# A hybrid decoder layer on eight cores: later weight DMAs in a chain, and a finer interleaving of the stages

## The chip, the cores and the metric

The kernel runs on all 8 cores of one Trainium2 chip, every core with its own share of the batch and no exchange between them. The metric is the device time of the slowest core, in microseconds. Engine names are those of the profile: PE (TensorE; PEld is its weight loads), DVE (VectorE), ACT (ScalarE), POOL (GpSimd), SP (SyncE, which only issues DMAs here).

## What is computed

One step of a one-layer decoder. The normalised input goes through one wide projection, and a gated linear attention (GLA) branch and a Mamba-2 (SSD) branch run on its slices. Their outputs are merged by two sigmoid gates and go through one output projection.

```python
hn = rmsnorm(x, norm_g)
proj = hn @ w_in                       # 1024 -> 4888
q, k, v, g, a_lr, z, xbc, dt_raw, gate_a, gate_b = split(proj)
log_a = log_sigmoid(a_lr @ w_a2 + b_a2) / 16
o, S_new = gla_recurrence(q * 64**-0.5, k, v, log_a, S0)      # chunked scan
o = rmsnorm(o) * silu(g)
xbc = silu(causal_conv(xbc))           # width 4
dt = softplus(dt_raw + dt_bias)
y, h_new = ssd_recurrence(xs, dt, -exp(a_log), B, C, h0)      # chunked scan
y = rmsnorm((y + d_skip * xs) * silu(z))
merged = sigmoid(gate_a) * (o @ w_br_gla) + sigmoid(gate_b) * (y @ w_br_ssd)
out = rmsnorm(x + merged @ w_out)
```

It is run for a prompt group (8 sequences of 2048 tokens, one for each core) and for a sample group (128 single tokens, 16 for each core).

## The kernel before

**Program order.** A small planner (class Prog) records operations in the order in which the Python code names them; each goes to the end of its engine's list, and waits on semaphores for what it reads and overwrites (by names of tiles, such as "tg" or "pt"). Every engine then works through its own list in that order, a DMA issue included: a DMA that waits holds all that stands behind it on the engine that issues it. So the order in which the generators below are advanced is the order of the work on every engine.

**Supersteps.** The 2048 tokens are handled as 8 supersteps of 256 (two chunks of 128). A superstep s has a stage 1a (lines 477 to 542: normalise x, transpose it into xnT, project the low-rank gate, dt, K and Q), a stage 1b (545 to 577: six column groups of the convolution, x0 to x5, then four of the gate G and four of Z), a stage 2 (579 to 738: both recurrences, chunk by chunk) and a stage 3 (740 to 775: eight column groups m0 to m7 of the merge, then the output rows of the two chunks, ti0 and ti1). Stages 1a and 1b of superstep 0 run alone; after that, lines 811 to 816 run stage 2 of s interleaved with stage 1a of s + 1, and stage 3 of s with stage 1b of s + 1. The last superstep has nothing to interleave. Then follows the sample phase (line 846), which the change leaves alone.

**Steps.** The stages are generators, and a step is what lies between two yields. In stage 2 each chunk has eight steps, numbered P1 to P8 for the first and P9 to P16 for the second:

- P1: the V projection (8 matmuls of 512 columns), transposes of K into pt, the cumulative decays (ccol); P2: 16 matmuls of decays (bcu), two subtractions on DVE (into tmp4 and tg), two masks on POOL (line 623); P3: transposes of x and B, xdt, exponentials on ACT; P4: Q K products and their mask.
- P5: the GLA outputs (bo), the state S_f and its copy on ACT, the sum of squares with Ln and Exp on ACT; P6: CsT, the C B products (bsc, line 685), the masked scores in scrB, xw, ogT; P7: the SSD outputs, the state hT_f and its copies hT_bf; P8: the product with z on POOL, sq on ACT, its sum on PE, Ln and Exp, ygT on DVE.

Stage 1a before has eight steps: two normalisations (each: Square on ACT, the reciprocal root and the scaling xn on POOL, 8 transposes on PE, xnT on DVE), the low-rank gate (16 columns, then wa, then Exp and Ln on ACT), dt (16 small matmuls, Exp and Ln on ACT, four scans on DVE, the exponentials eb and enb on ACT), K0, K1, Q0, Q1 (8 matmuls each and one DVE operation). Stage 2 takes two steps for each one of stage 1a. Stage 3 takes two steps (m0 m1, m2 m3, ...) for each three of stage 1b (x0 x1 x2, x3 x4 x5, ...), and so the last two Z groups come behind ti1.

**Buffers that tie the steps.** Stage 1 has two PSUM banks (POOL_A), stages 2 and 3 five others. One pt, xn, tg and cacc each: m + 1's tanh waits for m's sum on POOL, a convolution for the one before it.

**Weights.** Lines 443 and 444 put 13 DMAs for the column blocks of w_in on POOL's list, one behind the other, none with a wait: gate 16 columns, dt, K, Q, two blocks of the convolution, G, Z, V and four of the two gates (GA, GB). late_weights (lines 777 to 782) adds four more for the branch and output weights, before stage 1a(0). They convert from f32 to bf16 as they go.

Of the kernel before, what the change touches and what calls it, by code (L numbers as in the profile page):

```python
# [279 lines left out]
def build_program(with_sample=True, stop=None):  # L280
# [18 lines left out]
    with ExitStack() as st:  # L299
        k = K(nc, P, st)  # L300
# [139 lines left out]
        if lvl >= 2:  # L440
            k.dma("pool", "wa2", [(wa2[:, :], w_a2)], [], ["wa2"])
        if lvl >= 2:
            for (c0, c1) in col_blocks:
                k.dma("pool", "w_in_%d" % c0, [(w_in_bf[:, :, c0:c1], w_in_v[:, :, c0:c1])], [], ["w_in_%d" % c0])
# [32 lines left out]
        def stage1a(s):  # L477
# [4 lines left out]
            for ti in range(2):  # L482
                tile_idx = 2 * s + ti
                slot = tile_idx % 2
                xtn = "xt%d" % slot
                k.act(xn[:], xt[slot][:], AF.Square, [xtn], ["xn", "ss0"], accum_out=ss[:, 0:1])
                rstd_from_ss(0, D, 0)
                k.ts("pool", xn[:], xt[slot][:], sm[:, 0:1], None, ALU.mult, None, [xtn, "sm0"], ["xn"])
                ptv = pt[:, :].rearrange("p (kc t) -> p kc t", kc=8)
                k.trg([(ptv[:, kc, :], xn[:, kc * 128:(kc + 1) * 128], ident_bf[:]) for kc in range(8)], ["xn", "ident_bf"], ["pt"])  # L490
                k.tt("dve", xs_[:, :, ti * 128:(ti + 1) * 128], ptv, ng.unsqueeze(2).broadcast_to([128, 8, 128]), ALU.mult,
                     ["pt", "prm"], [xsn])
                if tile_idx + 2 < 2 * NSC:
                    load_x(tile_idx + 2)
                yield
# [8 lines left out]
            k.cp("act", alr[:, :], b[0:16, 0:SC], [bn], ["alr"])  # L504
            b, bn = bank(pool=POOL_A)
            bv = v4(b[:, :], 2)
            k.mmg([(bv[:, cc, :], wa2[:, cc * 128:(cc + 1) * 128], alr[:, :], True, True) for cc in range(2)], ["wa2", "alr"], [bn])
            for cc in range(2):
                k.act(eb[:, cc, :], bv[:, cc, :], AF.Exp, [bn, "nba2"], ["eb"], scale=-1.0, bias=nba2[:, cc:cc + 1])
# [8 lines left out]
            k.tt("dve", dtt[pb][:, :, :], bdt, dtb_rep[:, :].unsqueeze(1).broadcast_to([128, 2, 8]), ALU.add, [bn, "dtb_rep"], [dtn])  # L518
            k.act(dtt[pb][:, :, :], dtt[pb][:, :, :], AF.Exp, [dtn], [dtn])
            k.act(dtt[pb][:, :, :], dtt[pb][:, :, :], AF.Ln, [dtn], [dtn], bias=1.0)  # L520
            k.tt("dve", latok[pb][:, :, :], dtt[pb][:, :, :], A_rep[:, :].unsqueeze(1).broadcast_to([128, 2, 8]), ALU.mult,
# [10 lines left out]
            k.act(enb[:, :, :], bpos[:, :, :], AF.Exp, ["bpos"], ["enb"], scale=1.0 / 16)  # L532
            k.cp("pool", ebl[pb][:, :, :], eb[:, :, 127:SC:128], ["eb"], ["ebl" + sfx])
            yield
            for cc in range(2):
                b, bn = proj_fm(C_K + cc * 128, 128)
                k.tt("dve", ktT[pb][:, cc, :], b[:, 0:SC], enb[:, cc, :], ALU.mult, [bn, "enb"], ["ktT" + sfx])
                yield
            for cc in range(2):
                b, bn = proj_fm(C_Q + cc * 128, 128)  # L540
                k.stt(qtT[pb][:, cc, :], b[:, 0:SC], 0.125, eb[:, cc, :], ALU.mult, ALU.mult, [bn, "eb"], ["qtT" + sfx])
                yield


        def stage1b(s):
# [10 lines left out]
            for cc in range(6):  # L556
                b, bn = proj_fm(C_X + cc * 128, 128)
                k.cp("act", xbc_raw[:, cc, 3:SC + 3], b[:, 0:SC], [bn], ["xbc_raw"])
                k.ts("dve", cacc[:, :], xbc_raw[:, cc, 0:SC], cw(0, cc), cb[:, cc:cc + 1], ALU.mult, ALU.add, ["xbc_raw", "prm"], ["cacc"])
                for w in range(1, 4):  # L560
                    k.stt(cacc[:, :], xbc_raw[:, cc, w:w + SC], cw(w, cc), cacc[:, :], ALU.mult, ALU.add, ["xbc_raw", "prm", "cacc"], ["cacc"])
                if cc < 4:
# [7 lines left out]
            for cc in range(4):  # L570
                b, bn = proj_fm(C_G + cc * 128, 128)
                k.act(gs[pb][:, cc, :], b[:, 0:SC], AF.Silu, [bn], ["gs" + sfx])
                yield
            for cc in range(4):
                b, bn = proj_fm(C_Z + cc * 128, 128)
                k.act(zs[pb][:, cc, :], b[:, 0:SC], AF.Silu, [bn], ["zs" + sfx])
# [200 lines left out]
        def late_weights():  # L777
            k.dma("pool", "wbrg", [(wbrg[:, :, :], w_brg_d.rearrange("(kc p) c -> p kc c", p=128))], [], ["wbrg"])
            k.dma("pool", "wbrs", [(wbrs[:, :, :], w_brs_d.rearrange("(kc p) c -> p kc c", p=128))], [], ["wbrs"])
            wov = w_out_d.rearrange("(kc p) c -> p kc c", p=128)  # L780
            k.dma("pool", "wout0", [(wout[:, 0:4, :], wov[:, 0:4, :])], [], ["wout0"])
            k.dma("pool", "wout1", [(wout[:, 4:8, :], wov[:, 4:8, :])], [], ["wout1"])
# [22 lines left out]
        if nsc > 0 and (stop is None or stop[1] >= 1):  # L805
            load_x(0)
            load_x(1)
            late_weights()
            run(stage1a(0))
            run(stage1b(0))  # L810
            for s in range(nsc):
                nxt = s + 1 < nsc
                if stop is None or stop[1] >= 2:
                    interleave(stage2(s), stage1a(s + 1) if nxt else iter(()), 2, 1)
                if stop is None or stop[1] >= 3:
                    interleave(stage3(s), stage1b(s + 1) if nxt else iter(()), 2, 3)
# [373 lines left out]
```

How the kernel before makes its waits and increments, by code:

```python
        def replay(ename, eng):  # L155
            mysem = sems[ename]
            for o in ops[ename]:
                for (k, v) in o.waits:
                    eng.wait_ge(sems[k], v)
                if o.dma_key is not None:
                    instrs = o.fn(eng)
                    assert len(instrs) == o.dma_n, (len(instrs), o.dma_n)
                    for ins in instrs:
                        ins.then_inc(sems[o.dma_key], 16)
                elif o.fn is None:
                    eng.nop().then_inc(mysem, 1)
                else:
                    ins = o.fn(eng)
                    ins.then_inc(mysem, 1)
```

## Time and profile before

| what | value |
|---|---|
| median of 3 runs | 1222.62 us (1218.93 to 1236.65) |
| the profiled execution's own time | 1223.62 us |
| its span on the slowest core (core 3) | 1222.0 us |
| spans of the eight cores | 1210.2 to 1222.0 us |
| busy: PE, PEld | 726.2 us (59%), 482.7 us (40%) |
| busy: DVE, ACT, POOL | 516.8 us (42%), 319.3 us (26%), 182.1 us (15%) |
| DMA | 50.54 MB, the queue of POOL's DMAs takes 10.4% of 16 engines' span |

The span runs from the first instruction to the last on the slowest core; the time also holds what lies around it (1.6 us here). Busy times are sums over the whole span and so mix the stages. An engine's idle time counts only where it lies on the chain of waits that ends last.

### The profile page before, as it was taken

To read this page: it belongs to the slowest core of one execution; us is meant where nothing else is said; L and a number is where in the kernel's file an instruction comes from. 1 tells how busy PE (TensorE), PEld (TensorE's weight loads), DVE (VectorE), ACT (ScalarE), POOL (GpSimd) and SP (SyncE) were. 2 spreads that over 40 slices of the span, in tenths; PEclk is the share of its full clock that TensorE was granted. 3 is DMA by queue.
4 is the path that set the end of the run, shared out by engine and by line. 5 is a ranking of instruction groups with operands and counts; after the bars stand their busy time and mean duration, and the time that the engine had idled before them with its cause. 6 is when DMAs were issued, how large, how long until landed. Compare 5 with 4: busy or idle time off the path is not lost.

```text
span 1222.0 us, 14983 instructions; the slowest of 8 cores (1210.2 to 1222.0 us)
## 1 busy us (share of the span) xinstructions
PE 726.2 (59%) x4671; PEld 482.7 (40%) x4671; DVE 516.8 (42%) x1030; ACT 319.3 (26%) x678; POOL 182.1 (15%) x272
## 2 busy tenths in 40 slices
PE   1557675667756784688457846694678558330015
PEld 0343463345434652465236623562356336110001
DVE  2416443644344524643454345434633552123652
ACT  1233223322332223323332233224322322120001
POOL 6010012000210121011110120112001101101211
PEclk9766687668756775689567966796678669665557
DMA  9998002000200011001200020002000200103330
GB/s 143 178 167 136 1 1 89 15 1 1 87 18 1 1 52 53 1 1 32 72 1 1 6 98 1 1 1 69 0 1 1 70 5 1 43 16 84 94 109 2
DMA packets 29613, 50.54 MB, mean 41 GB/s; under 512 B 7098, under 2 KB 18973, under 8 KB 29536
## 3 DMA queue, kind: packets, MB, share of 16 engines
q0 software_dynamic: 17968, 22.60, 10.4%
q1 hardware_dynamic: 10160, 22.80, 6.4%
q10 hardware_dynamic: 1408, 4.20, 1.3%
q8 instruction: 38, 0.62, 0.2%
q14 instruction: 39, 0.32, 0.1%
HBM read 50.60 MB, written 13.30 MB: 52 GB/s over the span
## 4 chain that ended last, share of the span: by engine, by line
PE 31%; DVE 24%; issue 16%; ACT 13%; POOL 7%; DMA 4%; SPq 2%; DVEq 1%; ACTq 1%; POOLq 0%
PE pb L220 29%; DVE cacc L253 6%; DVE tg L253 3%; DVE S_f L239 2%; DVE hT_f L239 2%; ACT tg L234 2%; PE pt L228 2%; POOL xn L245 2%; DVE cacc L248 2%; ACT rs L234 1%; POOL mrgT L239 1%; ACT sq L234 1%; DVEq L159 1%; SPq L272 1%; POOL sm L239 1%
## 5 line engine op out<-in xcount | busy, mean ns | idle before, releaser
L220 PE MATMUL pb<-xnT,w_in_bf 128*128 128x256 bf16 (+1 forms) x2240 | 320.8, 306 | 74.1 <-ACT xbc_raw L234 46.5
L220 PEld LDWEIGHTS pb<-xnT,w_in_bf 128*128 128x128 bf16 (+1 forms) x2240 | 238.2, 108 | 135.4 <-issue 82.9
L253 DVE SCALAR_TENSOR_TENSOR tg<-tg,pb 128x512 f32<-128x512 f32 (+1 forms) x66 | 45.3, 687 | 182.0 <-ACT tg L234 144.7
L239 POOL TENSOR_TENSOR mrgT<-tg 128x256 bf16<-128x256 f32 x64 | 46.6, 728 | 337.9 <-DVE tg L253 323.0
L228 PE MATMUL pt<-ident_bf,xn 128*128 128x128 bf16 (+1 forms) x144 | 16.5, 285 | 128.3 <-POOL xn L245 123.8
L253 DVE SCALAR_TENSOR_TENSOR cacc<-xbc_raw,prm,cacc 128x256 f32<-128x256 f32 x144 | 73.7, 512 | 15.3
L220 PE MATMUL pb<-scrB,xdt 128*64 128x128 bf16 x128 | 39.0, 304 | 64.6 <-ACT hT_bf L234 36.3
L234 ACT ACTIVATE tg<-pb 128x512 f32<-128x512 f32 (+1 forms) x68 | 40.4, 594 | 111.7 <-PE pb L220 59.5
L228 PEld LDWEIGHTS pt<-ident_bf,xn 128*128 128x128 bf16 (+1 forms) x144 | 12.6, 130 | 132.2 <-issue 132.2
L220 PE MATMUL pb<-wout,mrgT 128*128 128x512 bf16 x256 | 61.2, 401 | 4.1 <-POOL mrgT L239 3.6
L239 POOL TENSOR_TENSOR tg<-tg,zs 128x512 f32<-128x512 f32 x16 | 21.0, 1313 | 266.0 <-DVE tg L253 266.0
L239 DVE TENSOR_TENSOR xnT<-pt,prm 128x1024 bf16<-128x1024 bf16 x16 | 19.6, 1224 | 91.4 <-PE pt L228 91.4
L220 PE MATMUL pb<-ogT,wbrg 128*128 128x256 bf16 x256 | 47.8, 320 | 11.4 <-DVE ygT L253 11.4
L220 PEld LDWEIGHTS pb<-scrB,xdt 128*64 128x64 bf16 x128 | 16.1, 126 | 85.6 <-issue 74.6
L220 PE MATMUL pb<-sq,ones_bf 128*128 128x128 bf16 (+1 forms) x80 | 17.6, 343 | 52.9 <-ACT sq L234 51.7
L234 ACT ACT_TABLE_LOAD x20 | 25.7, 1283 | 86.2 <-PE pb L220 55.7
L220 PE MATMUL pb<-w_in_bf,xnT 128*128 128x8 bf16 (+1 forms) x256 | 46.6, 333 | 0.0
L220 PE MATMUL pb<-ygT,wbrs 128*128 128x256 bf16 x256 | 46.2, 312 | 0.0
L234 ACT ACTIVATE hT_bf<-hT_f 64x256 bf16<-64x256 f32 x32 | 13.3, 416 | 125.8 <-DVE hT_f L239 125.8
L253 DVE SCALAR_TENSOR_TENSOR ygT<-tg,prm,pb 128x128 bf16<-128x128 f32 x64 | 22.2, 347 | 55.1 <-ACT pb L234 49.4
L253 DVE SCALAR_TENSOR_TENSOR tg<-xsT,dskc,pb 128x128 f32<-128x128 f32 x64 | 22.2, 347 | 54.0 <-PE pb L220 49.5
L220 PEld LDWEIGHTS pb<-wout,mrgT 128*128 128x128 bf16 x256 | 25.7, 102 | 37.4 <-issue 17.0
(195 smaller groups left out, 1137.2 us busy)
## 6 DMA issues: line engine op xcount, KB each, us to landing
xt<-xp SPq DMA_DIRECT2D x16, 512.0 KB, 5.0
xr<-xp SPq DMA_DIRECT2D x16, 512.0 KB, 3.9
yp<-xr POOLq DMA_DIRECT2D x16, 512.0 KB, 3.1
w_in_bf<-w_in POOLq DMA_DIRECT2D x7, 1024.0 KB, 59.7
wout<-w_out POOLq DMA_DIRECT2D x2, 1024.0 KB, 99.7
xt<-sgla SPq DMA_DIRECT2D x8, 256.0 KB, 3.9
glas<-xt ACTq DMA_DIRECT2D x8, 256.0 KB, 3.2
xt<-sssm SPq DMA_DIRECT2D x16, 128.0 KB, 2.7
```

The lines of the kernel that those rows point to most:

```text
L159: eng.wait_ge(sems[k], v)
L220: ins = e.matmul(o, lhsT=l, rhs=r, start=s0, stop=s1)
L228: ins = e.transpose(o, i, idn)
L234: return e.activation(out=out, in_=in_, func=func, **kw)
L239: return e.tensor_tensor(out=out, in0=in0, in1=in1, op=op)
L245: return e.tensor_scalar(out=out, in0=in0, scalar1=s1, scalar2=0.0, op0=ALU.mult, op1=ALU.add)
L248: return e.tensor_scalar(out=out, in0=in0, scalar1=s1, scalar2=s2, op0=op0, op1=op1)
L253: return e.scalar_tensor_tensor(out=out, in0=in0, scalar=scalar, in1=in1, op0=op0, op1=op1)
L272: return [e.dma_start(out=o, in_=i) for (o, i) in pairs]
```

## The change

Three things are changed.

1. The weight DMAs go through a helper, wdma. It adds to each a name "wthr0" to "wthr5" in turn as something that it writes, so that a DMA waits, on POOL, until the one six places before it has landed. The first eight column blocks (through Z) are issued where all 13 were. The other five (V, GA twice, GB twice), the branch weights and the output weights are issued in late_weights, which now stands behind stage 1b(0) instead of ahead of stage 1a(0). In POOL's list they then come behind stage 1b(0)'s last operation and ahead of all of stage 2(0) and stage 1a(1). The ninth to the thirteenth are V, GA, GA, GB, GB; then come the branch weights, of which the second waits for V to have landed, and the two halves of the output weights, which wait for the two GA blocks.

2. Stages 1a and 1b get more yields: 23 steps instead of 8 in stage 1a (f1 to f23), 40 instead of 14 in stage 1b.

3. The interleaving goes from 2 : 1 to 1 : 2 in stage 2 and from 2 : 3 to 1 : 5 in stage 3.

The orders that this makes, with commas inside a round:

- stage 2: (P1, Square 0, POOL's root and scaling 0), (P2, transposes 0, xnT 0), (P3, Square 1, scaling 1), (P4, transposes 1, xnT 1), (P5, low-rank projection, wa), (P6, its Exp and Ln, dt matmuls), (P7, dt's Exp and Ln, scans with eb and enb), (P8, ebl, K0 matmuls), (P9, ktT 0, K1 matmuls), (P10, ktT 1, Q0 matmuls), (P11, qtT 0, Q1 matmuls), (P12, qtT 1), P13, P14, P15, P16.
- stage 3, by PE's list: m0 x0 x1, m1 x2, m2 x3, m3 x4, m4 x5 g0, m5 g1 g2, m6 g3 z0 z1, m7 z2 z3, ti0, ti1.
- before, stage 2: (P1, P2, norm 0), (P3, P4, norm 1), (P5, P6, low-rank gate), (P7, P8, dt), (P9, P10, K0), (P11, P12, K1), (P13, P14, Q0), (P15, P16, Q1). Stage 3: m0 m1 x0 x1 x2, m2 m3 x3 x4 x5, m4 m5 g0 g1 g2, m6 m7 g3 z0 z1, ti0 ti1 z2 z3.

```diff
+        wthr = [0]
+
+        def wdma(key, out_ap, in_ap):
+            k.dma("pool", key, [(out_ap, in_ap)], [], [key, "wthr%d" % (wthr[0] % 6)])
+            wthr[0] += 1
+
+        N_EARLY = 8
         if lvl >= 2:
-            for (c0, c1) in col_blocks:
-                k.dma("pool", "w_in_%d" % c0, [(w_in_bf[:, :, c0:c1], w_in_v[:, :, c0:c1])], [], ["w_in_%d" % c0])
+            for (c0, c1) in col_blocks[:N_EARLY]:
+                wdma("w_in_%d" % c0, w_in_bf[:, :, c0:c1], w_in_v[:, :, c0:c1])
...
                 k.act(xn[:], xt[slot][:], AF.Square, [xtn], ["xn", "ss0"], accum_out=ss[:, 0:1])
+                yield
                 rstd_from_ss(0, D, 0)
                 k.ts("pool", xn[:], xt[slot][:], sm[:, 0:1], None, ALU.mult, None, [xtn, "sm0"], ["xn"])
+                yield
                 ptv = pt[:, :].rearrange("p (kc t) -> p kc t", kc=8)
                 k.trg([(ptv[:, kc, :], xn[:, kc * 128:(kc + 1) * 128], ident_bf[:]) for kc in range(8)], ["xn", "ident_bf"], ["pt"])
+                yield
...
             k.cp("act", alr[:, :], b[0:16, 0:SC], [bn], ["alr"])
+            yield
...
             k.mmg([(bv[:, cc, :], wa2[:, cc * 128:(cc + 1) * 128], alr[:, :], True, True) for cc in range(2)], ["wa2", "alr"], [bn])
+            yield
...
             k.tt("dve", dtt[pb][:, :, :], bdt, dtb_rep[:, :].unsqueeze(1).broadcast_to([128, 2, 8]), ALU.add, [bn, "dtb_rep"], [dtn])
+            yield
             k.act(dtt[pb][:, :, :], dtt[pb][:, :, :], AF.Exp, [dtn], [dtn])
             k.act(dtt[pb][:, :, :], dtt[pb][:, :, :], AF.Ln, [dtn], [dtn], bias=1.0)
+            yield
...
             k.act(enb[:, :, :], bpos[:, :, :], AF.Exp, ["bpos"], ["enb"], scale=1.0 / 16)
+            yield
             k.cp("pool", ebl[pb][:, :, :], eb[:, :, 127:SC:128], ["eb"], ["ebl" + sfx])
             yield
             for cc in range(2):
                 b, bn = proj_fm(C_K + cc * 128, 128)
+                yield
                 k.tt("dve", ktT[pb][:, cc, :], b[:, 0:SC], enb[:, cc, :], ALU.mult, [bn, "enb"], ["ktT" + sfx])
                 yield
             for cc in range(2):
                 b, bn = proj_fm(C_Q + cc * 128, 128)
+                yield
...
             for cc in range(6):
                 b, bn = proj_fm(C_X + cc * 128, 128)
+                yield
                 k.cp("act", xbc_raw[:, cc, 3:SC + 3], b[:, 0:SC], [bn], ["xbc_raw"])
+                yield
...
                     k.stt(cacc[:, :], xbc_raw[:, cc, w:w + SC], cw(w, cc), cacc[:, :], ALU.mult, ALU.add, ["xbc_raw", "prm", "cacc"], ["cacc"])
+                yield
...
                 b, bn = proj_fm(C_G + cc * 128, 128)
+                yield
...
                 b, bn = proj_fm(C_Z + cc * 128, 128)
+                yield
...
         def late_weights():
-            k.dma("pool", "wbrg", [(wbrg[:, :, :], w_brg_d.rearrange("(kc p) c -> p kc c", p=128))], [], ["wbrg"])
-            k.dma("pool", "wbrs", [(wbrs[:, :, :], w_brs_d.rearrange("(kc p) c -> p kc c", p=128))], [], ["wbrs"])
+            for (c0, c1) in col_blocks[N_EARLY:]:
+                wdma("w_in_%d" % c0, w_in_bf[:, :, c0:c1], w_in_v[:, :, c0:c1])
+            wdma("wbrg", wbrg[:, :, :], w_brg_d.rearrange("(kc p) c -> p kc c", p=128))
+            wdma("wbrs", wbrs[:, :, :], w_brs_d.rearrange("(kc p) c -> p kc c", p=128))
             wov = w_out_d.rearrange("(kc p) c -> p kc c", p=128)
-            k.dma("pool", "wout0", [(wout[:, 0:4, :], wov[:, 0:4, :])], [], ["wout0"])
-            k.dma("pool", "wout1", [(wout[:, 4:8, :], wov[:, 4:8, :])], [], ["wout1"])
+            wdma("wout0", wout[:, 0:4, :], wov[:, 0:4, :])
+            wdma("wout1", wout[:, 4:8, :], wov[:, 4:8, :])
...
-            late_weights()
             run(stage1a(0))
             run(stage1b(0))
+            late_weights()
             for s in range(nsc):
                 nxt = s + 1 < nsc
                 if stop is None or stop[1] >= 2:
-                    interleave(stage2(s), stage1a(s + 1) if nxt else iter(()), 2, 1)
+                    interleave(stage2(s), stage1a(s + 1) if nxt else iter(()), 1, 2)
                 if stop is None or stop[1] >= 3:
-                    interleave(stage3(s), stage1b(s + 1) if nxt else iter(()), 2, 3)
+                    interleave(stage3(s), stage1b(s + 1) if nxt else iter(()), 1, 5)
```

## Rows read from the trace of the kernel before

**Rows 1.** The page's first line, and its chain that ended last, by engine

```profile
span 1222.0 us, 14983 instructions; the slowest of 8 cores (1210.2 to 1222.0 us)
...
PE 31%; DVE 24%; issue 16%; ACT 13%; POOL 7%; DMA 4%; SPq 2%; DVEq 1%; ACTq 1%; POOLq 0%
```

**Rows 2.** Windows: length, busy by engine (instructions), granted clock; third superstep, then the last

```profile
321.30:390.50 69.20, 38.63 (x220) 23.01 (x218) 35.27 (x80) 24.15 (x51) 10.45 (x17) 0.62 0.14 46
390.50:449.80 59.30, 52.41 (x337) 38.24 (x338) 21.32 (x38) 13.35 (x29) 7.33 (x12) 0.75 0.00 1
949.00:1006.50 57.50, 28.01 (x146) 15.82 (x144) 30.29 (x69) 18.66 (x39) 7.08 (x10) 0.64 0.12 40
```

**Rows 3.** Timeline (start, length, [idle before <- releaser]): third superstep's stage 3, start of the next

```profile
399.39 0.60 ACT L234 ACTIVATE tg<-pb 128x512 f32<-128x512 f32 x1 [1.89 <-POOL mrgT L239]
...
403.67 0.37 ACT L234 ACTIVATE xbc_raw<-pb 128x256 f32<-128x256 f32 x1
...
410.06 0.58 ACT L234 ACTIVATE tg<-pb 128x512 f32<-128x512 f32 x1
...
412.52 0.60 ACT L234 ACTIVATE tg<-pb 128x512 f32<-128x512 f32 x1 [1.89 <-POOL mrgT L239]
...
413.54 1.21 PE L220 MATMUL pb<-xnT,w_in_bf 128*128 128x256 bf16 x8 [3.36 <-ACT xbc_raw L234]
...
426.62 1.86 PE L220 MATMUL pb<-xnT,w_in_bf 128*128 128x256 bf16 x8 [3.46 <-ACT gs L234]
...
439.28 8.58 PE L220 MATMUL pb<-wout,mrgT 128*128 128x512 bf16 x32
...
453.54 0.16 DVE L260 COPY ccol<-pb 128x8 f32<-128x8 f32 x1
```

**Rows 4.** Timeline, third superstep, start of stage 2

```profile
326.66 0.65 POOL L623 TENSOR_SCALAR_AFFINE_SELECT tmp<-tmp 128x512 f32<-128x512 f32 x1
...
330.42 1.01 PE L228 MATMUL pt<-ident_bf,xn 128*128 128x128 bf16 x8 [4.20 <-POOL xn L245]
```

**Rows 5.** Timeline, the same stage 2 from P6 to P13

```profile
348.53 0.69 DVE L239 TENSOR_TENSOR scrB<-decay,pb 128x512 bf16<-128x512 bf16 x1
...
349.08 0.42 PE L220 MATMUL pb<-alr,wa 16*128 16x256 bf16 x2 [2.21 <-ACT alr L234]
...
358.34 0.63 ACT L234 ACTIVATE sq<-tg 128x512 bf16<-128x512 f32 x1
...
359.50 4.04 PE L220 MATMUL pb<-w_in_bf,xnT 128*128 128x8 bf16 x24
...
362.61 0.53 ACT L234 ACTIVATE dtt<-dtt 128x16 f32<-128x16 f32 x2 [1.98 <-DVE dtt L239]
...
365.50 0.69 DVE L239 TENSOR_TENSOR tmp<-pb,ccol 128x512 f32<-128x512 f32 x1
...
365.96 0.61 ACT L234 ACTIVATE enb<-bpos 128x512 f32<-128x512 f32 x1
366.20 1.23 PE L220 MATMUL pb<-xnT,w_in_bf 128*128 128x256 bf16 x8
...
369.75 0.22 PE L220 MATMUL pb<-scrB,vtok 128*128 128x128 bf16 x1 [0.34 <-DVE scrB L239]
```

**Rows 6.** Timeline, first superstep: dt's matmuls, and PE's weight loads in stage 3

```profile
30.72 0.59 PE L220 MATMUL pb<-w_in_bf,xnT 128*128 128x8 bf16 x16
...
152.13 3.48 PEld L220 LDWEIGHTS pb<-xnT,w_in_bf 128*128 128x128 bf16 x32
```

**Rows 7.** DMA issues of windows 8.3:8.9 and 14.6:14.8: count, KB, us to landing

```profile
w_in_bf<-w_in POOLq DMA_DIRECT2D x1, 1024.0 KB, 42.4
...
w_in_bf<-w_in POOLq DMA_DIRECT2D x1, 1024.0 KB, 80.0
```

**Rows 8.** Timeline, end of stage 1b(0) and start of stage 2(0)

```profile
60.68 0.20 POOL L260 COPY xbc_raw<-xbc_raw 128x18 f32<-128x18 f32 x1 [24.29 <-DVE cacc L253]
...
78.01 1.01 PE L228 MATMUL pt<-ident_bf,xn 128*128 128x128 bf16 x8 [4.51 <-POOL xn L245]
```

## The prediction

> **What bounds the kernel now.** I read the page first, then windows of one stage each, then the timeline of one superstep line by line. The page's chain shows no engine that sets the end alone: PE has 31% of it, DVE 24%, ACT 13%, and 16% is issue [rows 1]. So I ask stage by stage which wait ends last. In the windows [rows 2], stage 2 of the third superstep takes 69.2 us, and no engine is busy for more than 38.6 of them. The last superstep's stage 2 has the same recurrences and nothing interleaved, and takes 57.5 us. Stage 2 is thus a chain of short steps handed from engine to engine, and stage 1a costs it 12 us because its operations stand in the same lists. Stage 3 takes 59.3 us with PE busy for 52.4; its timeline shows PE held twice, 3.36 us by a convolution copy on ACT and 3.46 us by a gate on ACT [rows 3]. The change only moves work; what counts is in front of what it is put.
>
> **Stage 2, seven supersteps.** The third superstep stands for all; the last has no stage 1a and stays.
>
> - POOL's root and scaling now come ahead of the two masks. The masks took 0.65 us each from 326.66 on and the root came behind them, so the first transposes, which waited 4.20 us for POOL, come 1.3 us sooner [rows 4]. The masks are wanted only after them. Value -1.3; no gain if the masks become late.
> - The C B products (bsc) now stand behind wa on PE. wa waits for ACT until 349.08 and ends at 349.50 [rows 5]; bsc needs some 0.3 more, so the first masked score, which began at 348.53, begins near 349.8. +1.3, which takes that gain back; bounds 0.5 and 1.5.
> - The main term. dt's Exp and Ln, the scans, eb and enb now stand in ACT's list ahead of P8's sq. Before they ran behind it: sq at 358.34, then dt's Exp from 362.61, and enb's end at 365.96 + 0.61 = 366.57 [rows 5]. That stretch of 3.96 us is a chain ACT, DVE, ACT that goes no faster elsewhere, and it now lies between hT_bf and sq. Behind sq stand its sum on PE, ygT, and in PE's list K0, V and the whole second chunk. +4.0; bounds 2.5 (if POOL's product makes sq late anyway) and 4.5.
> - P9's V comes behind K0 instead of dt's matmuls. dt and V together took 4.04 us [rows 5]; K0 took 1.23 us where the clock was up, and up to twice that after the longer idle time ahead of it, against 0.59 for dt's 16 small matmuls [rows 6]. +1.1; bounds 0.6 and 1.9.
> - K1 now stands ahead of P10's decay matmuls: 1.23 us, less an estimated 0.4 because the subtraction at 365.50 no longer waits for the scans. +0.8; bounds 0 and 1.3.
> - Q1 now stands ahead of P12's Q K products, Q0 only takes K0's old place. +0.9, that is 1.23 less the 0.34 that PE waited for DVE at 369.75 anyway; bounds 0 and 1.3.
> - From P13 on nothing is interleaved. That gives nothing back: K1, Q0 and Q1 stood there in times when PE waited.
>
> Sum: -1.3 + 1.3 + 4.0 + 1.1 + 0.8 + 0.9 = 6.8 us for a superstep, 48 for seven. From the bounds I take 28 to 60.
>
> **Stage 3, seven supersteps.** On ACT, a tanh followed by a convolution takes 4.28 us (399.39 to 403.67), each further convolution 3.2 (403.67 to 410.06 is two), and a tanh followed by a tanh 2.46 (410.06 to 412.52) [rows 3]. A round of two tanhs and three convolutions is thus 13.1 us, and two rounds and one more tanh 28.8. In the new order tanh and convolution alternate: m's sum on POOL runs beside the convolution, and one pair has two convolutions of which one lies beside a tanh. I get 4.3 + 4.6 + 10.5 + 4.3 = 23.7 us for the same work, 5 us less. This removes both of PE's waits (6.8 us) and the slower matmuls behind the second (8 took 1.86 us there against 1.21 behind the first; some 2 us until the clock is up), and brings a wait of some 2.2 us (g2 waits for g0's bank behind m5's tanh). But z2 and z3, which lay behind ti1, now lie ahead of ti0: 16 matmuls, 2.1 us at 0.134 us each (the output projection's 32 of twice the width took 8.58). At this rate the output projection so starts 6.8 + 2 - 2.2 - 2.1 = 4.5 us sooner. At 0.109 us each (3.48 us for 32, first superstep [rows 6]) my count gives 3.1, since ACT then holds PE oftener. What follows is not set by PE: from the output projection's start to ccol of the next P1 it is 14.3 us (439.28 to 453.54), a chain over DVE, ACT and POOL that the change doesn't touch. So the gain is what the output projection's start gives: 3.7 us as the mean of both kinds, 26 for seven. Bounds: 2 each if the clock stays down, 6.8 each if all of PE's waits counted; 14 to 48.
>
> **Weights.** Ahead of the first stage, POOL is free some 1 us sooner, since four DMA issues are gone from there: -1, none if x itself is late. The transfers are no less busy in that time, since the blocks that are left are the first of the same stream. At the other end, POOL meets the late DMAs at 60.9, behind the copy of xbc_raw [rows 8]. Six are issued at once; wbrs then waits for V's block, and the two halves of the output weights for GA's two. Blocks of 1024 KB land 7.2 us apart: the first of seven at about 8.6 + 42.4 = 51.0, the last at 14.2 + 80.0 = 94.2 [rows 7]. So the third late block lands near 61 + 3 x 7.2 = 82.6, and only then does POOL issue its last DMA and take up stage 2(0), at about 83.5. Behind it wait the root, the scaling and so the first transposes, at 78.01 before [rows 8], now near 85.7. With the 1.3 us that this superstep then doesn't gain: +9; bounds 4 (5 us a block) and 13 (8 us). V's block lands near 69, as PE wants it; all else is there before stage 3(0).
>
> The Trainium skill's page "DMA: Bandwidth & Descriptors", section "Anatomy of one DMA", fits one DMA from POOL as 2.0 us and its bytes at 436 GB/s; by this a late block would follow the last by an estimated 2.4 us, POOL would be free near 71, before its first mask, and the sum would be 1245. The rows say 7.2 with eight cores loading, so I keep them.
>
> **Sum.** 48 - 26 + 9 - 1 = +30 us. The profiled execution took 1223.6 us, its span and 1.6 around it; that is 1 us above the median of the runs. 1223.6 + 30 = 1253.6, so 1254. About 2%, 24.5 us, is what a measurement of this kernel can tell from no change: 1198 and 1247 are its ends.
>
> **Rivals.**
>
> - *Stage 3 gives back nearly all.* If PE starts the next V projection its full 6.5 us sooner and the next stage 2 profits from that, 48 - 46 + 9 - 1 = +10, 1234. For it: PE is busy for 52.4 of 59.3 us there. Against it: the 14.3 us from output projection to ccol.
> - *The finer order wins, faster than before.* The place is stage 3: with no long wait PE keeps the short matmul of 0.109 us and gains 9 us a superstep (6.8 of waits, the rest from the clock), while K0, K1 and Q1 hide in waits and stage 2 loses only 4.0. 28 - 63 + 9 - 1 = -27, 1197. It decides from where stage 3's gain exceeds stage 2's loss by 8 / 7 = 1.1 us a superstep. For it: two holds of over 3 us. Against it: the new hold behind dt's scans lets PE go idle for longer in stage 2.
> - *The chain holds nobody.* Late blocks with no x loads beside them land so fast that POOL is never late: the 9 us go, 1245. For it: the DMA engines are otherwise idle then. Against it: 7.2 us a block, and all cores load at once.
>
> **How the numbers follow.** My forecast, a loss in stage 2 that stage 3 only half repays, 0.58; its own range is 1238 to 1278. Stage 3 giving back nearly all 0.22, the finer order winning 0.12, the chain holding nobody 0.08. The time is 1254. The range of 1220 to 1276 takes in the second and the fourth and leaves out most of the third and the top of the first. Of the first, 0.49 lies above 1247; with a little of the others slower is 0.52. Faster has the third and the low end of the second, 0.13. Same has the rest, 0.35.
>
> **What would show it.** In stage 2 of the third superstep, sq should follow enb on ACT by no wait of its own, 4 us later than before against hT_bf, and the window from V to m0 should be near 76 us. In stage 3 the wait of 3.36 us should be gone, and 42 to 44 us lie between m0 and the output projection (48.7 before). POOL's last weight DMA should be issued near 83, and the first transposes of stage 2(0) near 85. I am wrong if stage 2 stays under 72 us, or if stage 3 falls by more than 6.

## The result, and the profile after

The changed kernel takes 1256.5 us (median), the kernel before took 1224.9 beside it: 1.0255 times as long, 95% interval 1.0211 to 1.0299. The forecast was 1254. The profiled execution of the changed kernel took 1257.1 us, with core 0 the slowest. Of its page, the first line and the chain by engine:

```profile
span 1255.4 us, 14905 instructions; the slowest of 8 cores (1247.3 to 1255.4 us)
...
PE 34%; DVE 24%; issue 15%; ACT 11%; DMA 7%; POOL 5%; SPq 2%; DVEq 1%; ACTq 1%; POOLq 0%
```

Against [rows 1] DMA rises from 4% to 7% of the chain: the page's list by line now has the weight blocks (`w_in_bf<-w_in`) with 3%, and did not name them before. The same windows as in [rows 2], on core 0: the third superstep's stage 2 (V to m0), its stage 3 with the output projection (m0 to the next V), and the last stage 2, which has nothing interleaved:

```profile
338.20:415.40 77.20, 35.92 (x220) 21.67 (x219) 37.94 (x82) 23.34 (x49) 11.01 (x17) 0.62 0.12 41
415.40:467.60 52.20, 45.40 (x336) 34.65 (x337) 19.08 (x34) 13.65 (x31) 6.75 (x11) 0.91 0.00 1
977.30:1036.40 59.10, 28.10 (x146) 15.71 (x145) 32.03 (x70) 17.95 (x37) 7.15 (x10) 0.62 0.11 38
```

Stage 2 is 8.0 us longer with the same work: PE is busy for less of it (35.9 us, 38.6 before), so all that was added is waiting. Stage 3 is 7.1 us shorter, at a granted clock of 0.91 in place of 0.75. But this sets core 0 against core 3, the slowest of each execution. The same two windows on core 0 of the kernel before:

```profile
319.00:389.90 70.90, 38.87 (x221) 23.06 (x220) 36.24 (x81) 23.98 (x51) 11.06 (x17) 0.60 0.13 45
389.90:443.90 54.00, 46.16 (x336) 35.15 (x337) 20.30 (x37) 13.31 (x29) 6.67 (x11) 0.89 0.01 1
```

Core for core, stage 2 is 6.3 us longer and stage 3 only 1.8 us shorter; most of the 7.1 us goes with the clock that core 3 had in that superstep (0.75, where core 0 had 0.89).

Start of the same stage 2, as [rows 4]. POOL's root (`sm`) and scaling (`xn`) now run ahead of the mask:

```profile
346.16 0.18 POOL L248 TENSOR_SCALAR sm<-ss 128x1 f32<-128x1 f32 x1
...
347.23 1.12 POOL L245 TENSOR_SCALAR xn<-xt,sm 128x1024 bf16<-128x1024 f32 x1 [0.18 <-POOL sm L239]
348.31 0.64 POOL L645 TENSOR_SCALAR_AFFINE_SELECT tmp<-tmp 128x512 f32<-128x512 f32 x1
...
348.60 1.01 PE L228 MATMUL pt<-ident_bf,xn 128*128 128x128 bf16 x8 [6.31 <-POOL xn L245]
```

Its middle and end, as [rows 5]:

```profile
367.26 0.58 PE L220 MATMUL pb<-alr,wa 16*128 16x256 bf16 x2 [2.42 <-ACT alr L234]
...
368.16 0.69 DVE L239 TENSOR_TENSOR scrB<-decay,pb 128x512 bf16<-128x512 bf16 x1 [1.48 <-PE pb L220]
...
376.62 1.32 POOL L239 TENSOR_TENSOR tg<-tg,zs 128x512 f32<-128x512 f32 x1 [17.75 <-DVE tg L253]
...
377.72 0.41 ACT L234 ACTIVATE hT_bf<-hT_f 64x256 bf16<-64x256 f32 x1 [4.29 <-DVE hT_f L239]
378.16 0.52 ACT L234 ACTIVATE dtt<-dtt 128x16 f32<-128x16 f32 x2
...
379.22 2.00 DVE L542 TENSOR_TENSOR_SCAN bpos<-ones_f,eb 128x128 f32<-128x128 f32 x4
381.32 0.63 ACT L234 ACTIVATE eb<-bpos 128x512 f32<-128x512 f32 x1 [2.64 <-DVE bpos L542]
381.86 0.61 ACT L234 ACTIVATE enb<-bpos 128x512 f32<-128x512 f32 x1
...
382.37 0.61 ACT L234 ACTIVATE sq<-tg 128x512 bf16<-128x512 f32 x1
...
383.13 0.58 PE L220 MATMUL pb<-sq,ones_bf 128*128 128x128 bf16 x4 [7.22 <-ACT sq L234]
```

POOL's product, the input of sq, is ready at 377.94, and ACT's copy of the state ends at 378.13. Yet sq begins at 382.37: ACT first issues dt's Exp and Ln, waits 2.64 us for the scans, and does eb and enb. sq itself shows no wait at all; the cost shows on PE, which stands still for 7.22 us ahead of the sums of sq. In the kernel before it stood still there for 3.02:

```profile
359.12 0.58 PE L220 MATMUL pb<-sq,ones_bf 128*128 128x128 bf16 x4 [3.02 <-ACT sq L234]
```

So the wait that ACT's list causes is found not on ACT but at PE, the engine behind it.

PE in stage 3, as [rows 3]: the holds of 3.36 and 3.46 us are now 2.16 and 3.21, and the output projection takes 7.07 us:

```profile
436.08 1.03 PE L220 MATMUL pb<-xnT,w_in_bf 128*128 128x256 bf16 x8 [0.37 <-ACT xbc_raw L234]
...
439.27 1.03 PE L220 MATMUL pb<-xnT,w_in_bf 128*128 128x256 bf16 x8 [2.16 <-ACT xbc_raw L234]
...
447.40 1.05 PE L220 MATMUL pb<-xnT,w_in_bf 128*128 128x256 bf16 x8 [3.21 <-ACT gs L234]
...
460.69 7.07 PE L220 MATMUL pb<-wout,mrgT 128*128 128x512 bf16 x32 [0.48 <-POOL mrgT L239]
```

The holds of [rows 3] are core 3's. On core 0 of the kernel before the same two were 5.10 and 2.17 us, and the output projection took 7.07 us there too; so the first hold is shortened by 2.9 us and the second lengthened by 1.0:

```profile
413.20 1.87 PE L220 MATMUL pb<-xnT,w_in_bf 128*128 128x256 bf16 x8 [5.10 <-ACT xbc_raw L234]
...
426.28 1.03 PE L220 MATMUL pb<-xnT,w_in_bf 128*128 128x256 bf16 x8 [2.17 <-ACT gs L234]
```

POOL at the end of the prologue, where [rows 8] had one short copy and then the transposes at 78.01, and PE's waits in the same stretch:

```profile
61.10 4.47 POOL L272 DMA_DIRECT2D w_in_bf<-w_in  x5 [0.31 <-issue]
65.53 0.79 POOL L272 DMA_DIRECT2D wbrg<-w_br_gla  x1
74.28 0.74 POOL L272 DMA_DIRECT2D wbrs<-w_br_ssd  x1 [7.97 <-DMA w_in_bf<-w_in]
81.35 0.74 POOL L272 DMA_DIRECT2D wout<-w_out  x1 [6.32 <-DMA w_in_bf<-w_in]
88.57 0.74 POOL L272 DMA_DIRECT2D wout<-w_out  x1 [6.48 <-DMA w_in_bf<-w_in]
...
90.45 1.12 POOL L245 TENSOR_SCALAR xn<-xt,sm 128x1024 bf16<-128x1024 f32 x1 [0.18 <-POOL sm L239]
```

```profile
73.89 3.57 PE L220 MATMUL pb<-w_in_bf,xnT 128*128 128x512 bf16 x8 [4.88 <-DMA w_in_bf<-w_in]
91.83 1.01 PE L228 MATMUL pt<-ident_bf,xn 128*128 128x128 bf16 x8 [11.09 <-POOL xn L245]
```

POOL issues six loads at once, then waits three times at the head of its list for an older block, and only then comes to the scaling that PE needs.

**Where the time went.** From PE's timeline on each of the eight cores I took the start of four things in each superstep: the first transposes, the first column sums (of sq), m0, the output projection. The table gives the first transposes of stage 2(0), and the sums of the stretches between these marks: over the seven supersteps with interleaving, the last column over the six borders between them. Each value is the middle one of the eight cores. The time is a run's median less that of the kernel before, run beside it.

| kernel | time against before | first transposes | to first sums, 7 | to m0, 7 | to output projection, 7 | to next transposes, 6 |
|---|---|---|---|---|---|---|
| before | 0 | 78.4 | 202.9 | 220.3 | 319.4 | 111.7 |
| after | +31.6 | 89.7 | 240.6 | 227.3 | 308.7 | 104.1 |
| e1 old weight loads | +21.1 | 76.9 | 239.9 | 226.6 | 313.0 | 104.1 |
| e2 only the loads | +15.9 | 92.8 | 204.4 | 220.3 | 320.3 | 111.3 |
| e3 only stage 3 | -20.0 | 79.2 | 204.4 | 218.4 | 306.2 | 111.6 |
| e4 only stage 2 | +44.1 | 77.2 | 238.3 | 229.4 | 326.4 | 105.7 |
| e5 dt behind sq | +9.3 | 76.7 | 211.3 | 225.2 | 327.0 | 106.1 |
| e6 late, no chain | +21.0 | 78.4 | 240.0 | 227.4 | 309.0 | 104.1 |
| e7 one empty step | -11.4 | 76.7 | 203.8 | 224.7 | 315.6 | 104.2 |
| e8 norm early | -64.6 | 77.3 | 165.8 | 219.1 | 306.7 | 103.8 |
| e9 norm in stage 3 | -76.7 | 75.3 | 177.3 | 218.9 | 311.6 | 71.6 |
| e10 repaired change | -12.5 | 76.3 | 207.3 | 224.0 | 305.7 | 103.8 |

On the middle core the change costs 11.4 us ahead of the first transposes, 37.7 up to the first sums, 7.0 behind them, and gives back 10.7 in stage 3 and 7.6 at the borders. The time rose by less than this sum, since the core that ended last before was slower than the middle one: the spans were 1210.2 to 1222.0 us before.

### The profile page after: what moved, and what is told of

It is laid out like the page before. It is cut to its first block, busy times and chain, and to the rows that moved or that the text cites. A ratio compares the mean times of both kernels' runs of the same rounds, so it can differ in the third digit from the quotient of the medians.

```text
span 1255.4 us, 14905 instructions; the slowest of 8 cores (1247.3 to 1255.4 us)
## 1 busy us (share of the span) xinstructions
PE 700.6 (56%) x4671; PEld 470.7 (37%) x4671; DVE 521.4 (42%) x1030; ACT 316.3 (25%) x678; POOL 182.4 (15%) x272
## 4 chain that ended last, share of the span: by engine, by line
PE 34%; DVE 24%; issue 15%; ACT 11%; DMA 7%; POOL 5%; SPq 2%; DVEq 1%; ACTq 1%; POOLq 0%
PE pb L220 32%; DVE cacc L253 5%; DMA w_in_bf<-w_in 3%; DVE tg L253 2%; DVE S_f L239 2%; DVE hT_f L239 2%; DVE xr L253 2%; ACT tg L234 2%; PE pt L228 2%; POOL xn L245 2%; POOL sm L239 1%; DVE scrB L239 1%; DVE cacc L248 1%; DVE tmp L253 1%; SPq L272 1%
## 5 line engine op out<-in xcount | busy, mean ns | idle before, releaser
L220 PE MATMUL pb<-xnT,w_in_bf 128*128 128x256 bf16 (+1 forms) x2240 | 305.4, 296 | 55.1 <-ACT xbc_raw L234 27.2
L220 PEld LDWEIGHTS pb<-xnT,w_in_bf 128*128 128x128 bf16 (+1 forms) x2240 | 232.1, 106 | 112.6 <-issue 69.1
L253 DVE SCALAR_TENSOR_TENSOR tg<-tg,pb 128x512 f32<-128x512 f32 (+1 forms) x66 | 45.3, 687 | 180.0 <-ACT tg L234 92.3
L253 DVE SCALAR_TENSOR_TENSOR cacc<-xbc_raw,prm,cacc 128x256 f32<-128x256 f32 x144 | 78.0, 542 | 15.4 <-DVE cacc L253 0.5
L234 ACT ACTIVATE tg<-pb 128x512 f32<-128x512 f32 (+1 forms) x68 | 40.1, 590 | 77.3 <-PE pb L220 60.9
L220 PE MATMUL pb<-ogT,wbrg 128*128 128x256 bf16 x256 | 43.7, 300 | 23.3 <-DVE ygT L253 23.3
L220 PEld LDWEIGHTS pb<-sq,ones_bf 128*128 128x128 bf16 x80 | 7.2, 121 | 89.5 <-issue 89.5
```

Of the source, the lines that this page charges most:

```text
L220: ins = e.matmul(o, lhsT=l, rhs=r, start=s0, stop=s1)
L234: return e.activation(out=out, in_=in_, func=func, **kw)
L253: return e.scalar_tensor_tensor(out=out, in0=in0, scalar=scalar, in1=in1, op0=op0, op1=op1)
```

## The experiments

**The three parts, each alone.** First the changed kernel with the weight loads of the kernel before:

```diff
-            run(stage1a(0))
-            run(stage1b(0))
             late_weights()
+            run(stage1a(0))
+            run(stage1b(0))
...
-            for (c0, c1) in col_blocks[:N_EARLY]:
-                wdma("w_in_%d" % c0, ...)
+            for (c0, c1) in col_blocks:
+                k.dma("pool", "w_in_%d" % c0, ...)
```

> The changed kernel with the weight loads of the kernel before (all column blocks at the start, the projections' weights ahead of the first tile, no chain). Account of the two traces: the chain holds POOL, and so the first transposes of stage 2, 13.8 us longer, and nothing later gives that back: 1256.5 - 13.8 = 1242.7 us, first transposes at about 78 us, all later stages as in the changed kernel. Rival, the chain holds nobody that counts: 1256 us. Rival, the late loads also disturb the first supersteps: under 1238 us.

Measured: 1243.6 us, ratio 1.0159, interval 1.0114 to 1.0205; 12.9 us less than the changed kernel's median, or 10.5 when each is set against the kernel before that ran beside it. The first transposes are back at 76.9. The late loads do hold what counts, and nothing later gives it back; whether it is their chain or their lateness is tried below.

The opposite: the kernel before with the new loads alone, chain and all:

```diff
-            late_weights()
             run(stage1a(0))
             run(stage1b(0))
+            late_weights()
...
-            for (c0, c1) in col_blocks:
-                k.dma("pool", "w_in_%d" % c0, ...)
+            for (c0, c1) in col_blocks[:N_EARLY]:
+                wdma("w_in_%d" % c0, ...)
```

> The kernel before with the new weight loads alone. Account: first transposes of stage 2 near 92 us in place of 78, every later superstep as before: 1224.9 + 13.8 = 1238.7 us. Rival, the kernel before has slack there (it starts its first stage 2 against the same weight loads): 1225 us. If the wait is paid in part by work that the old order would have waited for anyway, the value lies between the two.

Measured: 1238.4 us, ratio 1.0117, interval 1.0071 to 1.0163, with the first transposes at 92.8 and all other stretches within 2 us of the kernel before. The account holds, within 2 us.

Then stage 3's part alone:

```diff
-                    interleave(stage3(s), stage1b(s + 1) if nxt else iter(()), 2, 3)
+                    interleave(stage3(s), stage1b(s + 1) if nxt else iter(()), 1, 5)
```

with the change's new steps in stage 1b.

> The kernel before with stage 3's part of the change alone (the new steps of stage 1b, ratio 1:5). Account: the window from stage 3's first projection to the output projection falls by 2.8 us in each of 7 supersteps, 1224.9 - 20 = 1205 us; the prediction's term was 3.7 each, 1199 us. Rival, the gain of stage 3 is only stage 2's loss on the other side of the border (work that stage 2 was late with is cheap to finish): 1225 us.

Measured: 1202.5 us, ratio 0.9823, interval 0.9779 to 0.9868: 20.0 us less, so stage 3's new order is worth 2.9 us a superstep by itself. But the stretch from m0 to the output projection falls by only 1.9 us each on the middle core. The rest lies with the cores that ended last: in the kernel before this stretch takes 325.5 and 325.2 us on cores 3 and 7 and 313.6 to 320.6 on the others, in this run 306.0 to 308.1 on all eight. The granted clock is one thing that differs. Windows of the output projection and what PE does between it and the next V, in the third superstep of the kernel before, on core 0 and then on core 3 (the slowest):

```profile
435.29:443.94 8.65, 8.65 (x48) 4.69 (x49) 3.08 (x4) 1.53 (x3) 0.74 (x2) 1.00 0.01 2
...
439.28:449.78 10.50, 10.50 (x50) 5.23 (x48) 3.96 (x5) 1.54 (x3) 1.40 (x3) 0.81 0.00 0
```

and of the changed kernel, core 0:

```profile
460.69:467.60 6.91, 6.91 (x32) 3.14 (x33) 1.38 (x2) 1.21 (x3) 0.75 (x2) 1.00 0.00 0
```

Core 0 of the kernel before had 1.00, the upper level of 2.4 GHz; core 3 had 0.81, between the two levels, for the same instructions. Of the 8.65 us, 1.7 are two projections that the old ratio left over for behind the output projection. In the profiled executions with the new order of stage 3 (the changed kernel, e1, e3, e6, e8, e9, e10) this window is 6.7 to 6.9 us on every core, as the mean over the six borders; with the old order it is 8.4 to 9.9.

Stage 2's part alone, with the change's new steps in stage 1a:

```diff
-                    interleave(stage2(s), stage1a(s + 1) if nxt else iter(()), 2, 1)
+                    interleave(stage2(s), stage1a(s + 1) if nxt else iter(()), 1, 2)
```

> The kernel before with stage 2's part alone (the new steps of stage 1a, ratio 1:2). Account from the two traces: +6.5 us from the first transposes to stage 3's start and -1.3 us between the supersteps, in each of 7: 1224.9 + 36 = 1261 us. The prediction's terms would give +6.8 each, 1272 us. Rival, stage 2's loss is a share of what stage 3's new order took: 1240 us or less.

Measured: 1266.6 us, ratio 1.0355, interval 1.0297 to 1.0412. It is 44.1 us above the kernel before, where the account had 36. Stage 2 costs what it costs in the changed kernel (238.3 and 229.4 against 240.6 and 227.3); the surplus lies in stage 3, which with the old order takes 326.4 us where it took 319.4. The reason is not shown. On core 2 the granted clock of that stretch is 0.74 in two of its seven supersteps and 0.82 in two more, where core 0 of the kernel before has 0.87 to 0.89 throughout (its cores 2, 3, 6 and 7 have one such pair of supersteps, 0.82 and 0.74 to 0.76). But that is not all of it: cores 6 and 7 of this run have 0.86 to 0.89 throughout, and still take 326.0 and 324.4 us. With the new order of stage 3 the surplus does not show.

The three parts sum to +40 us, and the change measures +31.6. Stage 2 and 3 together (e1) measure +21.1 in place of 24, and the loads on top of them +10.5 in place of 15.9: the parts overlap.

**What it is in stage 2 that costs.** Two variants of stage 2's part alone, each with empty steps that only move what follows in stage 1a to a later place in the lists. So both also put K0 behind P9's V again, and K1, Q0 and Q1 one step later; up to the first sums this plays no part. In the first, dt's chain falls behind sq again:

```diff
             k.tt("dve", dtt[pb][:, :, :], bdt, ...)
             yield
+            yield
+            yield
             k.act(dtt[pb][:, :, :], dtt[pb][:, :, :], AF.Exp, [dtn], [dtn])
```

> Stage 2's part alone, with two empty steps more ahead of dt's Exp and Ln, so that Exp, Ln, the scans, eb and enb are issued behind the squares of stage 2 and ScalarE's order is that of the kernel before. If the squares' place behind the scans is the main cost (5.4 us from the first transposes to the first column sums, in each of 7 supersteps), 4 us of it each go: 28 us less than stage 2's part alone. If it is the finer alternation itself, or TensorE's new order, that costs, nothing goes.

Measured: 1234.3 us, ratio 1.0083, interval 1.0056 to 1.0110: 35 us less than stage 2's part alone. The stretch to the first sums fell from 238.3 to 211.3, that is 3.9 us in each of seven, with PE's order up to there as in the change and the ratio still 1:2. What is left there against the kernel before, 8.4 us or 1.2 each, is what the prediction had for bsc behind wa. Another 4.2 us went up to m0. Its timeline, same place as above:

```profile
360.36 0.41 ACT L234 ACTIVATE hT_bf<-hT_f 64x256 bf16<-64x256 f32 x1 [4.29 <-DVE hT_f L239]
360.80 0.63 ACT L234 ACTIVATE sq<-tg 128x512 bf16<-128x512 f32 x1
...
361.57 0.59 PE L220 MATMUL pb<-sq,ones_bf 128*128 128x128 bf16 x4 [3.02 <-ACT sq L234]
...
363.00 0.51 ACT L234 ACTIVATE dtt<-dtt 128x16 f32<-128x16 f32 x2
```

PE's wait is 3.02 us instead of 7.22. In the second variant one step moves wa behind the C B products, dt's matmuls behind P7 and the scans behind sq:

```diff
             k.cp("act", alr[:, :], b[0:16, 0:SC], [bn], ["alr"])
             yield
+            yield
             b, bn = bank(pool=POOL_A)
```

> Stage 2's part alone, with one empty step more behind the low-rank projection, so that wa's product is issued behind the scores' product (1.3 us each by the prediction) and the scans, eb and enb behind the squares, dt's Exp and Ln still ahead of them. By the account 4 + 1.3 us in each of 7 supersteps go: 37 us less than stage 2's part alone, that is no slower than the kernel before. If only the scans count and the scores' place does not: 28 us less. If the alternation itself costs: nothing.

Measured: 1213.6 us, ratio 0.9895, interval 0.9860 to 0.9930; 55 us less than stage 2's part alone, where 37 were expected. To the first sums it is 203.8 us, so 4.9 each went, and stage 2 is back where it was. Most of the other 20 us came behind it: 4.7 up to m0, and 10.8 in stage 3, whose time had risen in e4. Its timeline:

```profile
341.98 0.69 DVE L239 TENSOR_TENSOR scrB<-decay,pb 128x512 bf16<-128x512 bf16 x1
...
342.53 0.37 PE L220 MATMUL pb<-alr,wa 16*128 16x256 bf16 x2 [2.20 <-ACT alr L234]
...
351.66 0.52 ACT L234 ACTIVATE dtt<-dtt 128x16 f32<-128x16 f32 x2
352.09 0.61 ACT L234 ACTIVATE sq<-tg 128x512 bf16<-128x512 f32 x1
...
356.17 2.00 DVE L536 TENSOR_TENSOR_SCAN bpos<-ones_f,eb 128x128 f32<-128x128 f32 x4
```

Here dt's Exp and Ln still stand ahead of sq, and sq starts 0.43 us behind them. It was not these two that cost 4 us but the wait for the scans and the two Exps behind it. The masked score no longer waits for wa either. The ratio is thus not the cause of the loss up to the first sums; two places in the lists are, and one empty step puts both right.

**Late loads or a chain of loads?** The changed kernel with the loads as late as in the change, but none waiting for another:

```diff
-            k.dma("pool", key, [(out_ap, in_ap)], [], [key, "wthr%d" % (wthr[0] % 6)])
+            k.dma("pool", key, [(out_ap, in_ap)], [], [key, "wthr%d" % (wthr[0] % 64)])
```

> The changed kernel with the weight loads deferred as in the change but in no chain (no load waits for the sixth before it). POOL is then free once it has issued them, near 70 us, and the first transposes start near 78 us: 1256.5 - 13 = 1243 us. Rival, it is the late issue of the loads and not the chain that costs: first transposes still near 90 us, 1256 us. The first product of stage 2 waits for its own weight block in either case.

Measured: 1246.0 us, ratio 1.0182, interval 1.0149 to 1.0216: as far above the kernel before (21.0 us) as with the old loads (21.1). POOL and PE on core 0:

```profile
68.42 1.53 POOL L272 DMA_DIRECT2D wout<-w_out  x2
80.15 0.18 POOL L248 TENSOR_SCALAR sm<-ss 128x1 f32<-128x1 f32 x1 [10.20 <-ACT xn L234]
...
81.58 1.12 POOL L245 TENSOR_SCALAR xn<-xt,sm 128x1024 bf16<-128x1024 f32 x1 [0.17 <-POOL sm L239]
```

```profile
74.77 3.15 PE L220 MATMUL pb<-w_in_bf,xnT 128*128 128x512 bf16 x7 [4.03 <-DMA w_in_bf<-w_in]
82.96 0.61 PE L228 MATMUL pt<-ident_bf,xn 128*128 128x128 bf16 x8 [2.66 <-POOL xn L245]
```

POOL is free at 70 and then waits for ACT. V's block comes as late as in the changed kernel, and core 0's first transposes are some 5 us behind the middle core's, at 78.4. The lateness is not free: the middle core's are 1.5 us later than with the old loads (76.9), though the very first transposes of the kernel came 3.0 us sooner (17.18 for 20.23). But in the time it cancels out; what the loads' part costs is the chain.

**The change with its two places put right.** Old loads and the one empty step of e7, on the changed kernel:

```diff
-            run(stage1a(0))
-            run(stage1b(0))
             late_weights()
+            run(stage1a(0))
+            run(stage1b(0))
...
             k.cp("act", alr[:, :], b[0:16, 0:SC], [bn], ["alr"])
             yield
+            yield
```

> The changed kernel with the weight loads of the kernel before and one empty step behind the low-rank projection (the step that took 53 us from stage 2's part alone). If the parts add, 1222.5 + (1202.5 - 1222.5) + (1213.6 - 1225.1) = 1191 us; what stage 3's part and this order gain at the same place (the border of the supersteps) would be counted twice by that, so up to 1200 us. If the ratio 1:2 costs stage 2 something that the one step doesn't give back, over 1205 us, the time of stage 3's part alone.

Measured: 1204.3 us, ratio 0.9886, interval 0.9865 to 0.9908. The parts do not add: stage 3's part alone is no slower than this (1202.5 us; its ratio of 0.9823 is lower mainly because the kernel before took 1222.5 beside it and 1216.8 here). What e7 had gained in stage 3, stage 3's part gains as well (306.2 against 305.7 here). The borders are 7.8 us shorter than with stage 3's part alone, but stage 2, at 207.3 and 224.0 where that has 204.4 and 218.4, takes 8.5 us of it back. On top of stage 3's part the finer steps in stage 2 thus show no gain even with these two faults mended.

**A faster version.** If the place in the lists decides, the wait that is left at stage 2's start should yield to it too. On stage 3's part alone the norm is cut in two steps, its ACT and POOL work and its transposes, and an order written by hand takes the place of stage 2's ratio (p is a step of stage 2, f one of stage 1a):

```diff
                 k.ts("pool", xn[:], xt[slot][:], sm[:, 0:1], None, ALU.mult, None, [xtn, "sm0"], ["xn"])
+                yield
...
-                    interleave(stage2(s), stage1a(s + 1) if nxt else iter(()), 2, 1)
+                    by_list(stage2(s), stage1a(s + 1) if nxt else iter(()), "pfpffppfppfppfppfppfppfppf")
```

> The kernel before with stage 3's part, and in stage 2 an order of its own in place of a ratio: the norm of the second tile (its square on ScalarE, its scaling on POOL) is issued right behind the first tile's transposes, ahead of the third step's evictions, and its transposes two steps later. If the wait for POOL's scaled tile is what sets stage 2's start, up to 6 us in each of 7 supersteps go beside stage 3's 2.8: 1205 - 42 = 1163 us. If VectorE's and ScalarE's chain of stage 2 itself sets the end, as the rows of the bare last superstep would have it, nothing goes beside stage 3's: 1205 us.

Measured: 1160.4 us, ratio 0.9472, interval 0.9438 to 0.9507. PE's two sets of transposes in the third superstep:

```profile
309.10 1.01 PE L228 MATMUL pt<-ident_bf,xn 128*128 128x128 bf16 x8 [6.32 <-POOL xn L245]
...
314.16 1.01 PE L228 MATMUL pt<-ident_bf,xn 128*128 128x128 bf16 x8 [1.97 <-POOL xn L245]
```

They are 5.1 us apart where they were 10.5 (325.99 and 336.50 with stage 3's part alone, 348.60 and 359.11 in the changed kernel), and that reaches the end: 38.6 us less to the first sums than with stage 3's part alone, and 42 us less time. The first set still waits 6.32 us. So the first tile's norm was put into stage 3:

```diff
+        def norm_in(g3, ga):
+            for i, _ in enumerate(g3):
+                if i == 5:
+                    next(ga, None)
+                yield
...
-                    interleave(stage3(s), stage1b(s + 1) if nxt else iter(()), 1, 5)
+                    interleave(norm_in(stage3(s), g1a), stage1b(s + 1) if nxt else iter(()), 1, 5)
```

with `g1a` the stage 1a of the superstep after the next, and the list of stage 2 without its first f.

> The version with the second tile's norm early, and the first tile's norm too: its square and scaling are issued in stage 3, behind the sixth group, and both its own transposes and the second norm follow stage 2's second step. In the version before it the first transposes of a stage 2 wait 6.3 us for POOL's scaled tile in each of 7 supersteps. If that wait sets the start, up to 44 us go: 1160 - 44 = 1116 us. If the chain of stage 2 itself (VectorE and ScalarE from the first step to the projections of stage 3) takes the wait's place, little goes: the bare last stage 2 takes 59 us where these take 65, so 1118 us at the best and 1160 us if the second tile's norm then sets the end.

Measured: 1140.0 us, ratio 0.9369, interval 0.9351 to 0.9388, the fastest of all. Nearly half of the hoped for 44 us came: the median is 20 us lower than e8's, and the stretches of the table sum to 18 us less. (Against the kernel before it is 12 us, since that took 1216.8 us beside this run and 1225.1 beside e8.)

```profile
301.00 0.61 PE L228 MATMUL pt<-ident_bf,xn 128*128 128x128 bf16 x8 [0.92 <-ACT ktok L234]
...
306.27 1.12 POOL L245 TENSOR_SCALAR xn<-xt,sm 128x1024 bf16<-128x1024 f32 x1 [0.18 <-POOL sm L239]
307.65 1.01 PE L228 MATMUL pt<-ident_bf,xn 128*128 128x128 bf16 x8 [1.61 <-POOL xn L245]
```

The wait of 6.32 us is gone and the borders take 32 us less, but the second norm is late again: its transposes come 6.7 us behind the first, because POOL first issues an output DMA and does both masks, and the stretch to the first sums grows by 11.5 us. Stage 3, with one more square on ACT, is 4.8 us longer over seven. By the rows POOL's masks are the next thing to move; this was not tried.

## Why the prediction was right, and where it was not

The time held, and so did the mechanism in the main: stage 2 loses, stage 3 repays less than half, the chain of loads holds POOL. The terms, one by one:

- *dt's Exp, Ln and scans ahead of sq, +4.0, and bsc behind wa, +1.3: right.* To the first sums the change costs 37.7 / 7 = 5.4 us a superstep against 5.3; of e4's 5.1, e5 takes 3.9 away and e7 4.9. The prediction bound the first term by the right rows [rows 5], but Exp and Ln were not what mattered in it: e7 keeps them ahead of sq and pays only 0.4.
- *POOL's masks behind the root, -1.3: right.* The borders fell by 7.6 / 6 = 1.3 us.
- *K0, K1 and Q1 ahead of stage 2's own products, +2.8: over-sized.* It is 7.0 / 7 = 1.0 us. So most of these projections should run while PE would have waited, and the bound of 0 for K1 and for Q1 was nearer; which of the three costs what was not tried one by one. Stage 2 in all: 48 predicted; in the changed kernel 37.7 + 7.0 - 7.6 = 37, and alone (e4) 44, of which 7 lie in stage 3.
- *Stage 3, -3.7 each: over-sized.* Alone it is worth 20.0 / 7 = 2.9 in the time, and up to the output projection, on the middle core, 1.9 alone and 10.7 / 7 = 1.5 in the change. Where the prediction expected 42 to 44 us from m0 to the output projection, core 0 has 42.1 to 45.3. It let both of PE's waits go and one of some 2.2 us come; holds of 2.16 and 3.21 us are there. The rows it used were core 3's in a superstep that ran at 0.81, with its output projection of 8.58 us [rows 3]; on core 0 of the same execution that was 7.07 us, and the holds were 5.10 and 2.17 where the rows have 3.36 and 3.46. Part of what looked like a cost of the order was one core's clock. The prediction's own sign of being wrong, stage 3 falling by more than 6 us, even comes up between the slowest cores in the third superstep (7.1); core for core it is 1.8 there.
- *POOL's hold, +9 less 1: under-sized.* It is 10.5 to 12.9 us (e1), and 15.9 alone (e2). The spacing was right: POOL goes on at 74.28, 81.35 and 88.57, 7.1 and 7.2 us apart, for 7.2 [rows 7]. What failed is the step "near 61 + 3 x 7.2": the first block did not land 7.2 us after its issue at 61.1, but just ahead of 73.89, over 12 us after it. With that, POOL is free at 89.3 and not at 83.5, and 7.7 us for the first transposes became 11.4 on the middle core (13.8 from core 3 before to core 0 after). The 1 us at the other end was right in size: the very first transposes are at 18.73 for 20.21.

That the time came within 3 us is in part luck, for the errors cancelled: 48, -26 and +8 made +30, and 44, -20 and +16, less the overlap of the parts, make +32.

Of the rivals, stage 3 gave back at most 2.9 us a superstep and not 6.5 or 9, and the chain did hold POOL. The rule by which POOL would have been free near 71 us (the Trainium skill, "DMA: Bandwidth & Descriptors", "Anatomy of one DMA") does not agree with this trace: blocks of 1024 KB followed each other by 7.1 us, not by the estimated 2.4, with eight cores loading. That estimate takes a block's 1024 KB in bf16; counted as the f32 that is read, twice as much, the same fit gives an estimated 4.8 us, which is still less than 7.1.

## What to carry to other kernels

Here a step put into another stage's list cost what its longest wait cost the first thing behind it on the same engine: look for that thing, and read the price at the engine that waits for it. A DMA that waits for an older one at the head of a compute engine's list holds that engine's computation as well (POOL for 8.0, 6.3 and 6.5 us). Before a stage is costed from the slowest core's rows, compare its matmuls with another core's: what differs for the same instructions is the clock and not the order.

## What the runs showed of the hardware

- The same instructions ran at different granted clocks on cores of one execution: the window behind the output projection was 8.65 us at 1.00 on core 0 and 10.50 at 0.81 on core 3. With the new order of stage 3 all cores had 6.7 to 6.9 us in the profiled executions.
- The 0.81 comes in long stretches. On core 3 of the kernel before it stands in place of 1.00, in turn with 0.50, from 295 to 456 us. That takes in the whole third superstep, from which the rows were read; cores 2, 6 and 7 have the same stretch, the other four none. e4, e5 and e7 show such stretches of some 160 us too, always on both cores of a neighbouring pair (0 and 1, 2 and 3, and so on) and from late in a stage 3 on; e2 and the seven executions with the new order of stage 3 show none. What brings it about stays open.
- The first of the late weight blocks took over 12 us from issue to its first use, whether six loads were issued at once (the changed kernel) or nine (e6: issued from 62.50 on, used at 74.77); the following ones came 7.1 and 7.2 us apart. In the changed kernel's trace almost nothing moved for the first 3 us (61 to 64: 2 GB/s), then 103 to 146 GB/s until the block was in, and 155 to 170 GB/s after that; why it is slower at first was not tried.
